# Order of keys, state tiles, sample attention and first branches in a hybrid mixer layer on eight cores

## Chip, cores and metric

The kernel runs on 8 cores of one Trainium2 chip. The metric is the device time of the slowest core in microseconds (us). Cores 0 to 3 and 4 to 7 are the two dies. Engines: TensorE (PE), VectorE (DVE), ScalarE (ACT), GpSimd (POOL) and SyncE (SP, which only issues DMAs).

## The reference

One layer of a hybrid decoder: x is normalised, projected by w_in, and goes through three gated branches whose sum is projected by w_out, normalised again and added to x. Prompt: 4 x 2048 tokens; samples: 128 x 8 tokens, each with its own state.

```python
def mixer_layer(x, start, pool_buf, C0, n0, m0, mem_k, mem_v, ...):
    h = rmsnorm(x, g_pre)
    pv, pz, q, k, v, o, z, ig, fg, cq, cz, ga, gb, gc = split(h @ w_in)
    p, new_buf = pool_mixer(pv, pool_buf, start)          # trailing means of 2, 4, 8, 16 tokens minus the token
    ya = (grouped(p, w_pool_grp) * pool_scale * silu(pz)) @ w_br_pool
    hb, C, n, m = mlstm(q, k, v, ig + b_i, fg + b_f, C0, n0, m0)
    yb = (sigmoid(o) * hb * silu(z)) @ w_br_mlstm
    yc = (cross_attn(cq, mem_k, mem_v) * silu(cz)) @ w_br_mem
    merged = sigmoid(ga) * ya + sigmoid(gb) * yb + sigmoid(gc) * yc
    return x + rmsnorm(merged @ w_out, g_post), new_buf, C, n, m

def mlstm_chunk_step(carry, inp):                         # chunk of 128 tokens, 4 heads of 512
    s = einsum('bhtd,bhsd->bhts', q, k) * dw
    num = einsum('bhts,bhsd->bhtd', s, v) + inter_w * einsum('bhvk,bhtk->bhtv', C0, q)
    h = num / max(abs(den), exp(-m))
    C_new = decay * C0 + einsum('bhs,bhsv,bhsk->bhvk', w, v, k)
```

The outputs are y for prompt and samples and all new states; C of the samples alone is 128 x 4 x 512 x 512 floats read and written.

## The kernel before

Each core takes half a prompt sequence (1024 tokens, 8 row tiles of 128) and 16 samples (128 tokens, the ninth tile). A core with the second half also needs the mLSTM state after the first half, so every core computes keys and values of 1024 "prefix" tokens as well (8 tiles, normalised once, stored to the DRAM tensor hps and loaded back into three buffers hp).

Stages: start (x tiles 0 to 18 are scaled by `stats` and transposed by `norm`; between them the projections `cq`, `cz`, `kt`, `vm` and the gates); the mLSTM part with four heads; the pool part; the branches; the output projection.

`schedule()` writes out one list of steps by hand, and every engine walks that same list and picks its own part. A **group** is a projection of 16 matmuls into one PSUM bank: `k`, `v`, `o`, `z` (nine row tiles each, 512 columns), `q` (twelve groups of 384 columns), `kp`, `vp` (eight prefix tiles each, 512 columns), in the end `pv`, `pz`, `grp`. Between groups stand side steps:

- `sc`, `nrm`, `at`, `av`: cross attention of prompt tiles; the output row goes from yTa to the DRAM tensor yin (semaphore s_yc, on SP).
- `sK`, `sV` (8 each), `sa`, `so`, `sy`: sample attention with 32 cached KV tiles, loaded by `kvl` steps on GpSimd. It holds two banks, so TensorE's ring of banks is 5 instead of 6 wide from sK 0 to sV 7.
- `fa`, `fn`: state of the prefix (TensorE), evicted to Cst by VectorE, cast to Cb by ScalarE.
- `kT`, `S`, `X`, `ym` for each of 8 own chunks, in the zone of each head (z groups and what follows them), one X every two groups. In `X` TensorE computes the row output num (which reads Cb), the denominator, and four state updates U. VectorE then does the small denominator operations (L1361 to L1368), four sums into Cst (L1374), and the row output `by` (L1384). `ym` transposes by.
- `preA`, `preB`, `preC`, 16 times (`cast`, `unit`), `post` per head: the state of the samples in 64 tiles of 1 MB. C0f is loaded by SP (three buffers), cast to C0b by ScalarE (L996), used by TensorE in `unit` (L762, and four products C0 in ring banks at L768), updated by VectorE (L1431), stored by SP; the load of tile u + 2 is issued at unit u, once the store of tile u - 1 has landed.

The list `jobs` sets these paced steps: each has a gap, and when the count of groups since the last job reaches the gap, it is put behind the group.

Order of groups before: kp and k of head 0, then per head (k for heads 1 to 3), vp, v, q, o, z, and in the zone kp of the next head. Weights are in eight slots W; GpSimd loads them in the order of `wkeys`, each when the group that used the slot last is done, in the same queue as the KV tiles. k and v (2 MB in bf16 each) alternate with the four q pieces, o and z.

ScalarE issues the hp loads behind the eviction of each kp and vp group (`hp_load`, L838). VectorE's normalising step `stats` needs x and gbc, for the memory tiles 9 and 10 gmb. In the branches, step br(fb, b, tg) is a gate group and a branch group; b = 0 is pool, 1 mLSTM (reads yTm), 2 attention (reads yTc), in the order BORDER = (0, 2, 1). yTc and yTm are loaded by SP at the step `ld`. In the last column block, SP waits for each store of y before it loads the x tile that reuses its buffer (L1689).

Of the kernel before, what the change touches and what calls it, by code (L numbers as in the profile page):

```python
# [30 lines left out]
def schedule():  # L31
# [18 lines left out]
    jobs = [(2.0, "first", [("kvl", n) for n in range(4)])]  # L50
    for p in range(8):
        jobs.append((3.6, None, [("sK", p)] + [("kvl", n) for n in (2 * p + 4, 2 * p + 5) if n < 8 or n >= 12] + [("sx",)] * (p == 7)))
    jobs.append((2.0, None, [("sa",)]))
    for p in range(8):
        jobs.append((3.6, None, [("sV", p)] + [("kvl", n) for n in (2 * p + 20, 2 * p + 21) if n < 32] + [("so",)] * (p == 7)))
    jobs.append((2.0, None, [("sy",)]))
    for h in range(4):
        jobs += [(1.0, ("q", h, 3, 2), [("preA", h)]), (1.0, None, [("preB", h)]), (1.0, None, [("preC", h)])]
        for r in range(4):
            for kc in range(4):  # L60
                jobs += [(1.45, None, [("cast", h, r, kc)]), (2.0, None, [("unit", h, r, kc)] + [("fin", h)] * (r == 3 and kc == 3))]
        jobs.append((2.0, None, [("post", h)]))
    due = 0.0

    def group(g, *sides):
# [4 lines left out]
        if jobs and due >= jobs[0][0]:  # L70
            gap, after, what = jobs[0]
            if after is None or after == "first" or after in s:
# [14 lines left out]
    first = [("kp", 0, ch) for ch in range(8)] + [("k", 0, i) for i in range(NT)]  # L87
    for n, g in enumerate(first):
        group(g, *side.get(n, []))
    tail = side.get(17, []) + [("kvl", n) for n in range(8, 12)]  # L90

    late = {}
    for h in range(4):
        if h:
            for i in range(NT):
                group(("k", h, i), *late.get(i, []))
        body = [("vp", h, ch) for ch in range(8)] + [("v", h, i) for i in range(NT)]
        body += [("q", h, dc, tg) for dc in range(4) for tg in range(3)] + [("o", h, i) for i in range(NT)]
        sides = {}
        for kc in range(4):  # L100
            sides.setdefault(8 + kc, []).append(("fa", h, kc))
        sides.setdefault(12, []).append(("fn", h))
        if h == 0:
            sides.setdefault(0, []).extend(tail)
# [3 lines left out]
        if h < 3:  # L108
            zone += [("kp", h + 1, ch) for ch in range(8)]
# [19 lines left out]
        late = {n - len(zone): x for n, x in sides.items()}  # L129
# [7 lines left out]
    for fb in range(16):  # L137
        for b in BORDER:
            for tg in range(3):
                s.append(("br", fb, b, tg))  # L140
# [5 lines left out]
    return s  # L146

# [14 lines left out]
def build():  # L162
# [27 lines left out]
    with ExitStack() as es:  # L190
# [63 lines left out]
        KV = [at_("KV%d" % i, (8192 if i < 4 else 45056) + 4096 * i, [128, 2048], BF16) for i in range(8)]  # L254
# [28 lines left out]
        acc = [at_("acc%d" % i, 114688 + 1536 * i, [128, TG], F32) for i in range(3)]  # L283
# [17 lines left out]
        s_qx = sem("qx"); s_kv = sems("kv", 8); s_kvu = sem("kv_used"); s_so = sem("sample_out")  # L301
# [8 lines left out]
        s_xr = sems("xr", 5); s_osq = sem("osq"); s_ost = sem("ost"); s_ors = sem("ors"); s_og = sem("og"); s_yo = sems("y_out", 5); s_ylast = sem("y_last")  # L310
# [33 lines left out]
        for fb in range(16):  # L344
            for b in BORDER:
                wkeys += [(BRANCHES[b][2], fb), (BRANCHES[b][0], fb)]
# [56 lines left out]
        def kv_place(n):  # L403

            return (n % 4, 16 * (n // 4 + 1)) if n < 8 else (4 + n % 4, 16 * (n // 4 - 1))
# [39 lines left out]
        with nc.Block() as block:  # L445

            @block.tensor
            def _(pe):
# [54 lines left out]
                for at, step in enumerate(steps):  # L503
# [150 lines left out]
                    elif kind == "kp" or kind == "vp":  # L654
                        _, h, ch = step
                        n = h * 16 + ch + (8 if kind == "vp" else 0)
# [168 lines left out]
            def _(act):  # L825
# [10 lines left out]
                def hp_load(n):  # L836
                    if n < 64:
# [3 lines left out]
                act.dma_start(out=call[:], in_=c_all).then_inc(s_csp, 16)  # L841
                act.dma_start(out=gmb[:], in_=g_mem.partition_broadcast(128)).then_inc(s_gbm, 16)
                act.dma_start(out=n0Tf[:], in_=snT).then_inc(s_n0t, 16)
                nkv = nbs = nout = 0
                bs_user = []
                for step in steps:
# [82 lines left out]
                    elif kind == "kp":  # L929
# [4 lines left out]
                        hp_load(h * 16 + ch + 3)  # L934
                    elif kind == "vp":
# [4 lines left out]
                        hp_load(h * 16 + 8 + ch + 3)  # L940
# [117 lines left out]
            def _(dve):  # L1058
# [166 lines left out]
                nout = 0  # L1225
                for step in steps:
# [127 lines left out]
                    elif kind == "X":  # L1354
# [14 lines left out]
                        for kc in range(4):  # L1369
                            b = bank(("U", h, i, kc))  # L1370
                            dve.wait_ge(*full(("U", h, i, kc)))
                            dve.wait_ge(*drained(("U", h, i - 1, kc) if i else ("fa", h, kc)))
                            dve.wait_ge(s_cb, 4 * u + kc + 1)
                            dve.scalar_tensor_tensor(out=Cst[:, kc, :], in0=Cst[:, kc, :], scalar=dall[:, ch, h:h + 1], in1=ps[b][:],  # L1374
                                                     op0=ALU.mult, op1=ALU.add).then_inc(s_drn[b], 1)
# [6 lines left out]
                        elif h:  # L1382
                            dve.wait_ge(*full(("ym", h - 1, 6 + i)))
                        dve.scalar_tensor_tensor(out=by[i % 2][:], in0=ps[b][:], scalar=rr_[:, 1:2], in1=oz_of(h, i),  # L1384
                                                 op0=ALU.mult, op1=ALU.mult).then_inc(s_drn[b], 1)
                    elif kind == "state":
# [69 lines left out]
                    elif kind == "br":  # L1456
# [10 lines left out]
                        n = (fb * 3 + pos) * 3 + tg  # L1467
                        dve.wait_ge(*full(key))
                        dve.wait_ge(*drained(("g", fb, bi, tg)))
                        if pos == 0:  # L1470
                            if fb:
                                dve.wait_ge(s_mg, (fb - 1) * 3 + tg + 1)
                            dve.tensor_tensor(out=acc[tg][:], in0=ps[b][:, 0:TG], in1=bs[n % 3][:], op=ALU.mult).then_inc(s_drn[b], 1)  # L1473
                        else:
                            q = fb * 6 + (pos - 1) * 3 + tg
# [332 lines left out]
```

## Time and profile before

| | us |
|---|---|
| median of 3 runs | 2449.3 (2436.22 to 2772.9) |
| the profiled execution | 2446.92, span of its slowest core 2445.4 |
| spans of the eight cores | 2401.0 to 2445.4 |
| TensorE busy | 2207.8 (90%) |
| VectorE busy | 798.2 (33%) |
| ScalarE busy | 616.4 (25%) |
| DMA | 374.04 MB, 153 GB/s |

The span runs from the first to the last instruction of a core. TensorE waits where its queue's next instruction needs a semaphore; the profile names the one that came last. The granted clock is the share of 2.4 GHz that TensorE was given; its mean is 0.957 on this core.

### The profile page before, as it was taken

What the parts mean: (1) busy time and instruction counts of PE and PEld (TensorE: products, weight loads), DVE (VectorE), ACT (ScalarE), POOL (GpSimd) and SP (SyncE); (2) the same over time, 40 slices, a digit from 0 to 9 for tenths busy, and PEclk for the clock granted to TensorE, in tenths of its full rate; (3) what the DMA queues carried; (4) which work ended last, traced back from release to release, by engine and by line L of the source; (5) the groups of instructions that cost most, each with busy time, mean ns of one, the idle gap of its engine ahead of it and who ended that gap; (6) DMA issues with size and microseconds to landing.
All of it is one profiled execution on the core that took longest, in us unless ns stands there. A gap on an engine that the chain in (4) does not pass through costs nothing.

```text
span 2445.4 us, 37065 instructions; the slowest of 8 cores (2401.0 to 2445.4 us)
## 1 busy us (share of the span) xinstructions
PE 2207.8 (90%) x13338; PEld 1172.1 (48%) x13338; DVE 798.2 (33%) x1575; ACT 616.4 (25%) x1004; POOL 117.5 (5%) x216
## 2 busy tenths in 40 slices
PE   3997779988899898999889996988999999999997
PEld 2664444544344343444434443544666666666543
DVE  3322421124233352334514255672222222222225
ACT  3353321033221342224422253321111111111122
POOL 0100000100000000000000000000000000000000
PEclk9998899999999899999999998999999999999999
DMA  9889756845657666594885856977344434434546
GB/s 258 199 176 184 172 114 126 140 78 163 199 191 213 173 171 193 184 239 127 222 211 153 234 126 147 253 212 202 57 73 70 68 64 72 73 57 74 131 94 224
DMA packets 89297, 374.04 MB, mean 153 GB/s; under 512 B 10770, under 2 KB 18706, under 8 KB 67474
## 3 DMA queue, kind: packets, MB, share of 16 engines
q0 software_dynamic: 38976, 135.45, 34.2%
q1 hardware_dynamic: 40210, 199.52, 24.1%
q10 hardware_dynamic: 9936, 36.70, 4.3%
q8 instruction: 114, 1.87, 0.3%
q14 instruction: 61, 0.50, 0.1%
HBM read 412.23 MB, written 95.29 MB: 208 GB/s over the span
## 4 chain that ended last, share of the span: by engine, by line
PE 76%; DMA 14%; DVE 4%; issue 3%; ACT 1%; SPq 0%; DVEq 0%; POOL 0%; ACTq 0%; POOLq 0%
PE ps L469 72%; DMA s_hp<-hps 4%; DMA s_C0f<-sC 3%; DMA s_hist<-spT 1%; DMA s_xt<-xm 1%; PE ps L476 1%; DVE s_gbc L1374 1%; DMA s_yTm<-yin 1%; DMA s_KV<-ckT 1%; PE ps L768 1%; DMA s_n<-sn 1%; DVE s_sA L1191 1%; PE ps L635 1%; PE ps L762 1%; DVE s_C0f L1431 1%
## 5 line engine op out<-in xcount | busy, mean ns | idle before, releaser
L469 PE MATMUL ps<-s_hT,s_W 128*128 128x384 bf16 x4608 | 804.2, 331 | 11.7 <-DVE s_hT L1244 6.6
L469 PEld LDWEIGHTS ps<-s_hT,s_W 128*128 128x128 bf16 x4608 | 453.2, 99 | 321.9 <-issue 39.6
L469 PE MATMUL ps<-s_W,s_hT 128*128 128x512 bf16 x2304 | 523.8, 384 | 15.3 <-DVE s_by L1384 15.3
L469 PEld LDWEIGHTS ps<-s_W,s_hT 128*128 128x128 bf16 x2304 | 223.3, 99 | 286.9 <-issue 38.2
L469 PE MATMUL ps<-s_W,s_hp 128*128 128x512 bf16 x1024 | 253.4, 407 | 49.6 <-DMA s_hp<-hps 46.2
L1431 DVE SCALAR_TENSOR_TENSOR s_C0f<-s_C0f,s_dsall,ps 128x512 f32<-128x512 f32 x256 | 174.6, 742 | 277.1 <-PE ps L768 276.7
L834 ACT ACTIVATE s_bs<-ps 128x384 bf16<-128x384 f32 x144 | 70.7, 491 | 558.5 <-PE ps L469 558.5
L469 PEld LDWEIGHTS ps<-s_W,s_hp 128*128 128x128 bf16 x1024 | 102.9, 103 | 188.2 <-issue 92.2
L1479 DVE TENSOR_TENSOR s_bt<-ps,s_bs 128x384 f32<-128x384 f32 x96 | 53.5, 557 | 336.0 <-PE ps L469 336.0
L996 ACT CAST s_C0b<-s_C0f 128x2048 bf16<-128x2048 f32 x64 | 121.2, 1894 | 154.7 <-DMA s_C0f<-sC 154.6
L1514 POOL DMA_DIRECT2D s_W<-w_in x112 | 62.9, 564 | 1750.5 <-PE ps L469 1652.1
L469 PE MATMUL ps<-s_yTm,s_W 128*128 128x384 bf16 x768 | 134.7, 329 | 9.0 <-DMA s_yTm<-yin 9.0
L469 PE MATMUL ps<-s_W,s_MG 128*128 128x512 bf16 x576 | 124.5, 379 | 1.8 <-DVE s_MG L1486 1.8
L1062 DVE CAST s_R<-ps 128x512 bf16<-128x512 f32 (+2 forms) x80 | 46.7, 584 | 219.1 <-PE ps L469 219.1
L469 PEld LDWEIGHTS ps<-s_yTm,s_W 128*128 128x128 bf16 x768 | 75.7, 99 | 60.3 <-issue 11.6
L469 PEld LDWEIGHTS ps<-s_W,s_MG 128*128 128x128 bf16 x576 | 56.3, 98 | 69.9 <-issue 2.1
L1374 DVE SCALAR_TENSOR_TENSOR s_gbc<-s_gbc,s_dall,ps 128x512 f32<-128x512 f32 x128 | 87.1, 742 | 2.4
L981 ACT ACTIVATE s_Cb<-s_gbc,s_dall 128x512 bf16<-128x512 f32 x112 | 75.5, 722 | 21.8 <-DVE s_gbc L1374 21.8
L834 ACT ACTIVATE s_R<-ps 128x512 bf16<-128x512 f32 x64 | 38.2, 597 | 153.7 <-PE ps L469 153.7
L1473 DVE TENSOR_TENSOR s_acc<-ps,s_bs 128x384 f32<-128x384 f32 x48 | 26.7, 557 | 148.4 <-PE ps L469 145.6
L469 PE MATMUL ps<-s_yTp,s_W 128*128 128x384 bf16 x384 | 70.2, 326 | 0.0
L469 PE MATMUL ps<-s_yTc,s_W 128*128 128x384 bf16 x384 | 70.2, 326 | 0.0
(236 smaller groups left out, 1465.9 us busy)
## 6 DMA issues: line engine op xcount, KB each, us to landing
s_C0f<-sC SPq DMA_DIRECT2D x64, 1024.0 KB, 10.3
Cs<-s_C0f SPq DMA_DIRECT2D x64, 1024.0 KB, 6.2
s_W<-w_in POOLq DMA_DIRECT2D x96, 512.0 KB, 8.1
s_W<-w_in POOLq DMA_DIRECT2D x16, 2048.0 KB, 23.6
s_hp<-hps ACTq DMA_DIRECT2D x64, 512.0 KB, 9.8
s_xt<-xm SPq DMA_DIRECT2D x9, 1024.0 KB, 17.7
s_xt<-xp SPq DMA_DIRECT2D x8, 1024.0 KB, 6.6
s_KV<-ckT POOLq DMA_DIRECT2D x16, 512.0 KB, 15.2
```

The costliest lines, as they stand in the source:

```text
L469: ins = pe.matmul(out, lhsT=lhs[n], rhs=rhs[n], start=(n == 0), stop=(n == len(lhs) - 1))
L476: ins = pe.transpose(out=out[0:a.shape[1], c:c + a.shape[0]], in_=a, identity=ident[0:a.shape[0], 0:a.shape[0]])
L635: ins = pe.matmul(ps[bk][32 * g:32 * g + 32, hh * 256:(hh + 1) * 256], lhsT=qx[:, k, j, :], rhs=KV[kv_place(n0_ + q)[0]][:, c0:c0 + 256], ...
L834: act.activation(out=dst, in_=ps[b][:] if src is None else src, func=func, scale=scale).then_inc(s_drn[b], 1)
L981: act.activation(out=Cb[:, kc, :], in_=Cst[:, kc, :], func=AF.Copy, scale=dall[:, 9 + i, h:h + 1]).then_inc(s_cb, 1)
L996: act.copy(out=C0b[u % 2][:], in_=C0f[u % 3][:]).then_inc(s_c0b, 1)
L1062: dve.tensor_copy(out=dst, in_=ps[b][:] if src is None else src).then_inc(s_drn[b], 1)
L1374: dve.scalar_tensor_tensor(out=Cst[:, kc, :], in0=Cst[:, kc, :], scalar=dall[:, ch, h:h + 1], in1=ps[b][:], op0=ALU.mult, op1=ALU.add).the ...
L1431: dve.scalar_tensor_tensor(out=C0f[u % 3][:, g, :], in0=C0f[u % 3][:, g, :], scalar=dsall[:, 4 * g + r, h:h + 1], in1=ps[b][:], op0=ALU.mu ...
L1473: dve.tensor_tensor(out=acc[tg][:], in0=ps[b][:, 0:TG], in1=bs[n % 3][:], op=ALU.mult).then_inc(s_drn[b], 1)
L1479: dve.tensor_tensor(out=bt2[q % 2][:], in0=ps[b][:, 0:TG], in1=bs[n % 3][:], op=ALU.mult).then_inc(s_drn[b], 1)
L1514: pool.dma_start(out=dst, in_=src).then_inc(s_W[wslot[k]], 16)
```

## The change

1. Groups: head 0 starts with its nine k groups; in each head kp and vp alternate over one hp tile (`n = h * 8 + ch`, 32 hp loads instead of 64); the zones of heads 0 to 2 end with the k groups of the next head.
2. `X` on VectorE: `by` ahead of the four sums into Cst.
3. KV: nine buffers instead of eight (five in the second ring), tiles 8 to 12 loaded together, behind a wait for the eight stored rows (s_yc); the job after sK 3 has a gap of 6.6 groups instead of 3.6. The gap from a cast is 1.4 instead of 1.45.
4. Branches: (0, pool), (0, attention), (1, pool), (1, attention), (0, mLSTM), (1, mLSTM), then as before; three more acc tiles; weights in that order.
5. Start: call, gmb and n0T are issued by SP behind x tile 8 instead of first by ScalarE; the first two weight pieces wait for x tiles 0 and 1.
6. End: x tiles 5 to 8 are loaded by GpSimd.

```diff
-            for kc in range(4):
-                jobs += [(1.45, None, [("cast", h, r, kc)]), ...
+                jobs += [(1.4, None, [("cast", h, r, kc)]), ...
...
+        jobs.append((6.6 if p == 4 else 3.6, None, [("sK", p)] + kv_after(p) + [("sx",)] * (p == 7)))
...
-    first = [("kp", 0, ch) for ch in range(8)] + [("k", 0, i) for i in range(NT)]
-        body = [("vp", h, ch) for ch in range(8)] + [("v", h, i) for i in range(NT)]
+        if h == 0:
             for i in range(NT):
+                group(("k", 0, i), *side.pop(i, []))
+        body = [(kind, h, ch) for ch in range(8) for kind in ("kp", "vp")] + [("v", h, i) for i in range(NT)]
...
+            sides[17 - NT] += [("kvl", n) for n in range(8, 13)]
...
-            zone += [("kp", h + 1, ch) for ch in range(8)]
+            zone += [("k", h + 1, i) for i in range(NT)]
...
+def kv_after(p):
+    if p < 2:
+        return [("kvl", n) for n in (2 * p + 4, 2 * p + 5)]
+    return [("kvl", n) for n in range(13, 32) if (n - 5) // 2 == p]
+
+def branch_order():
+    first = [(0, 0), (0, 2), (1, 0), (1, 2), (0, 1), (1, 1)]
+    return first + [(fb, b) for fb in range(2, 16) for b in BORDER]
...
                         evac(step, kpp[:, ch, :])
-                        hp_load(h * 16 + ch + 3)
...
                         evac(step, vpp(ch), scale=wsc[:, ch, h:h + 1])
-                        hp_load(h * 16 + 8 + ch + 3)
+                        hp_load(h * 8 + ch + 3)
...
                         dve.reciprocal(out=rr_[:, 1:2], in_=rr_[:, 0:1]).then_inc(s_rr, 1)
-                        for kc in range(4):
-                            ... (the four sums into Cst)
                         dve.wait_ge(s_rr, u + 1)
...
                         dve.scalar_tensor_tensor(out=by[i % 2][:], in0=ps[b][:], scalar=rr_[:, 1:2], in1=oz_of(h, i), ...
+                        for kc in range(4):
+                            ... (the four sums into Cst)
...
+                pool.wait_ge(s_xt[0], 16)
                 w_load(queue.pop(0))
+                pool.wait_ge(s_xt[1], 16)
                 w_load(queue.pop(0))
...
                         elif n == 8:
                             pool.wait_ge(*full(("av", 7, 1)))
+                            pool.wait_ge(s_yc, 16 * 8)
...
+                    elif kind == "out" and step[1] == 3 and step[2] < 4:
+                        pool.wait_ge(s_yo[i], 16)
+                        pool.dma_start(out=xr[i][0][0], in_=xm[(i + 5) * 128:(i + 6) * 128, :]).then_inc(s_xlate[i], 16)
...
+                        if t == 4:
+                            sp.dma_start(out=gmb[:], in_=g_mem.partition_broadcast(128)).then_inc(s_gbm, 16)
+                            sp.dma_start(out=call[:], in_=c_all).then_inc(s_csp, 16)
+                            sp.dma_start(out=n0Tf[:], in_=snT).then_inc(s_n0t, 16)
```

## Rows read from the trace of the kernel before

**Rows 1.** The page: busy us (share) and instructions of each engine.

```profile
PE 2207.8 (90%) x13338; PEld 1172.1 (48%) x13338; DVE 798.2 (33%) x1575; ACT 616.4 (25%) x1004; POOL 117.5 (5%) x216
```

**Rows 2.** Waits of TensorE over the span: total us, times, longest us.

```profile
PE ps L469 <- DMA s_hp<-hps: 46.2, 13, 15.9
...
PE ps L762 <- ACT s_C0b L996: 23.3, 8, 5.5
PE ps L469 <- DVE s_by L1384: 18.5, 6, 3.6
PE ps L768 <- DVE s_by L1384: 17.9, 6, 3.0
PE ps L635 <- DMA s_KV<-ckT: 17.8, 1, 17.8
...
PE ps L476 <- DVE s_by L1384: 6.2, 7, 3.2
```

**Rows 3.** Timeline of TensorE, vp of head 1: start, us, what [idle before].

```profile
665.34 6.25 PE L469 MATMUL ps<-s_W,s_hp 128*128 128x512 bf16 x16 [5.69 <-DMA s_hp<-hps]
...
684.00 3.61 PE L469 MATMUL ps<-s_W,s_hp 128*128 128x512 bf16 x16 [0.63 <-DMA s_hp<-hps]
```

**Rows 4.** Waits of TensorE in 640 to 700, 950 to 1000, 1250 to 1300.

```profile
PE ps L469 <- DMA s_hp<-hps: 9.2, 4, 5.7
...
PE ps L469 <- DMA s_hp<-hps: 9.4, 3, 5.7
...
PE ps L469 <- DMA s_hp<-hps: 10.3, 3, 4.4
```

**Rows 5.** Chain that ended last, output projection (36 groups): start, us, what.

```profile
2306.13 124.49 PE ps L469 x576
```

**Rows 6.** The same chain, vp of head 2.

```profile
962.54 21.43 DMA s_hp<-hps
```

**Rows 7.** Timelines of GpSimd and TensorE before the first group; landings of W, 195 to 300.

```profile
218.67 0.75 POOL L1514 DMA_DIRECT2D s_W<-w_in  x1 [22.09 <-PE ps L469]
...
240.61 5.29 PE L469 MATMUL ps<-s_W,s_hp 128*128 128x512 bf16 x16 [15.95 <-DMA s_hp<-hps]
...
DMA to landing us min/median/max: 20.1/20.5/32.3
```

**Rows 8.** DMA issues in 345 to 347 and 372 to 374: KB each, median us to landing.

```profile
s_KV<-ckT POOLq DMA_DIRECT2D x3, 512.0 KB, 23.5
...
s_KV<-ckT POOLq DMA_DIRECT2D x2, 512.0 KB, 8.7
```

**Rows 9.** Timeline of VectorE in X of head 1.

```profile
821.54 2.72 DVE L1374 SCALAR_TENSOR_TENSOR s_gbc<-s_gbc,s_dall,ps 128x512 f32<-128x512 f32 x4
824.18 0.74 DVE L1384 SCALAR_TENSOR_TENSOR s_by<-ps,s_rr_,s_R 128x512 bf16<-128x512 f32 x1
```

**Rows 10.** Waits of TensorE in 500 to 570, the ring of five banks.

```profile
PE ps L469 <- DVE s_by L1384: 12.1, 4, 3.6
```

**Rows 11.** Timeline of TensorE, a unit behind X in head 1, and the next group.

```profile
825.07 0.83 PE L768 MATMUL ps<-s_Rs,s_kj 32*128 32x512 bf16 x3 [2.99 <-DVE s_by L1384]
825.84 6.23 PE L469 MATMUL ps<-s_W,s_hT 128*128 128x512 bf16 x16
```

**Rows 12.** Timelines of ScalarE and TensorE: Cb casts and the next X.

```profile
881.99 2.70 ACT L981 ACTIVATE s_Cb<-s_gbc,s_dall 128x512 bf16<-128x512 f32 x4 [0.79 <-DVE s_gbc L1374]
...
889.92 1.03 PE L469 MATMUL ps<-s_Cb,s_R 128*128 128x512 bf16 x4
```

**Rows 13.** Timeline of TensorE, first mLSTM branch.

```profile
1704.11 4.84 PE L469 MATMUL ps<-s_yTm,s_W 128*128 128x384 bf16 x16 [8.96 <-DMA s_yTm<-yin]
```

**Rows 14.** Chain that ended last, from the start: start, us, what.

```profile
2.44 30.64 DMA s_xt<-xm
```

**Rows 15.** Stretch 13 to 20: busy us of each engine, granted clock, DMA share, GB/s.

```profile
13.00:20.00 7.00, 1.08 (x11) 1.11 (x12) 2.51 (x2) 3.57 (x5) 0.00 (x0) 1.00 1.01 254
```

**Rows 16.** DMA issues in 730 to 745, the q part of head 1: median us to landing.

```profile
s_C0f<-sC SPq DMA_DIRECT2D x1, 1024.0 KB, 18.9
```

More of the change, by code:

```diff
@@ L60, in schedule @@
             for kc in range(4):
-                jobs += [(1.45, None, [("cast", h, r, kc)]), (2.0, None, [("unit", h, r, kc)] + [("fin", h)] * (r == 3 and kc == 3))]
+                jobs += [(1.4, None, [("cast", h, r, kc)]), (2.0, None, [("unit", h, r, kc)] + [("fin", h)] * (r == 3 and kc == 3))]
         jobs.append((2.0, None, [("post", h)]))
@@ L71, in group @@
             gap, after, what = jobs[0]
-            if after is None or after == "first" or after in s:
+            if after is None or after in s:
                 s.extend(what)
@@ L128, in schedule @@
                     s.append(parts.pop(0))
-        late = {n - len(zone): x for n, x in sides.items()}
+        assert not sides
     for gap, after, what in jobs:
@@ L136, in schedule @@
     s.append(("ld",))
[L137 to L140, printed above, removed]
+    s += [("br", fb, b, tg) for fb, b in branch_order() for tg in range(3)]
     s += [("out", cb, i) for cb in range(2) for i in range(NT)] + [("out", 2, i) for i in range(5)]
@@ L253, in build @@
         C0f = [at_("C0f%d" % i, (61440, 69632, 113408)[i], [128, 4, 512], F32) for i in range(3)]
-        KV = [at_("KV%d" % i, (8192 if i < 4 else 45056) + 4096 * i, [128, 2048], BF16) for i in range(8)]
+        KV = [at_("KV%d" % i, 102912 if i == 8 else (8192 if i < 4 else 45056) + 4096 * i, [128, 2048], BF16) for i in range(9)]
         Cb = at_("Cb", 77824, [128, 4, 512], BF16)
@@ L282, in build @@
         bt2 = [at_("bt%d" % i, 73728 + 1536 * i, [128, TG], F32) for i in range(2)]
-        acc = [at_("acc%d" % i, 114688 + 1536 * i, [128, TG], F32) for i in range(3)]
+        acc = [at_("acc%d" % i, (114688 if i < 3 else 105472) + 1536 * i, [128, TG], F32) for i in range(6)]
         bs = [at_("bs%d" % i, 119296 + 768 * i, [128, TG], BF16) for i in range(3)]
@@ L343, in build @@
                 wkeys += [("pz", 2 * n - 2), ("pz", 2 * n - 1)]
-        for fb in range(16):
-            for b in BORDER:
-                wkeys += [(BRANCHES[b][2], fb), (BRANCHES[b][0], fb)]
+        for fb, b in branch_order():
+            wkeys += [(BRANCHES[b][2], fb), (BRANCHES[b][0], fb)]
         wkeys += [("out", c) for c in range(4)]
@@ L836, in hp_load @@
                 def hp_load(n):
-                    if n < 64:
+                    if n < 32:
                         act.dma_start(out=hp[n % 3][:], in_=hps[n % 8]).then_inc(s_hl[n % 3], 16)
                 act.dma_start(out=gbc[:], in_=g_pre.partition_broadcast(128)).then_inc(s_gbc, 16)
-                act.dma_start(out=call[:], in_=c_all).then_inc(s_csp, 16)
-                act.dma_start(out=gmb[:], in_=g_mem.partition_broadcast(128)).then_inc(s_gbm, 16)
-                act.dma_start(out=n0Tf[:], in_=snT).then_inc(s_n0t, 16)
                 nkv = nbs = nout = 0
@@ L1225, in _ @@
                 nout = 0
+                bt_user = []
                 for step in steps:
```

66 lines of the change are left out of this document (29 added, 37 removed).

## The prediction, as it was made before the result

> **What bounds the kernel now.** I read the page's busy shares first: TensorE is busy 2207.8 us of a span of 2445.4 us [rows 1], so 238 us of idle time, and whatever matmuls lose at half clock behind it, is all that an edit of order can win. Second, who TensorE waited for [rows 2]: hp tiles 46.2 us, the row output `by` of VectorE 18.5 + 17.9 + 6.2 = 42.6 us, a cast of a state tile (C0b) 23.3 us, one KV tile 17.8 us. Third, TensorE's timeline around these waits, because a wait has an echo. After 5.69 us of idle time a group of 16 matmuls took 6.25 us, after 0.63 us it took 3.61 us [rows 3]: the granted clock falls to the lower of its two levels (1.2 and 2.4 GHz), and the group behind pays up to 2.6 us more. From group 0 of the mLSTM part to the last branch TensorE is the bound, so a wait removed there is time won unless the next one takes its place.
>
> **Own keys first, then kp and vp of one tile in turn.** Before, each hp tile is loaded twice per head and used by one group; the next load into its buffer is issued after that group's eviction, so about two groups (2 x 3.45 = 6.9 us; 36 groups of the output took 124.49 us [rows 5], 3.46 each) remain for it. In heads 1 to 3 it comes late 4, 3 and 3 times: 9.2 + 9.4 + 10.3 = 28.9 us [rows 4]. In these stretches four q weight pieces, issued when the k weights fall free, share the DMA engines. After, one load serves kp and vp: four groups (13.8 us) remain, 32 of 64 loads are gone, and the q pieces are issued only after the last kp, when the hp loads are over. The longest hp piece of the chain, 21.43 us [rows 6], was measured under the traffic that goes. Echoes: 6.25 - 3.61 for the first late group of a head, about 1.7 for a second; 12.9 over the three heads. Gain 28.9 + 12.9 = 41.8 us. Bounds: 20 (21.43 us stays now and then and half comes back) to 43. In head 0 two short hp waits (0.87 and 0.44, what the 46.2 leaves beside 15.95 and 28.9) go: 1.3.
> The first group no longer needs hp: it needs the k weights alone. TensorE began it at 240.61 after 15.95 us of idle time; the k weights were issued at 218.67 and the earlier of the two loads landed after some 20.1 to 20.5 us, at 239.1 [rows 7]. So the wait named hp is almost wholly a weight wait, and only 1.5 us go. The v weights (32.3 us to landing) are needed 10 groups later instead of 17, still after they land. For heads 1 to 3 that same lead is 10 groups with five X steps between, over 34.5 us; the cover holds.
>
> **KV tiles.** The fifth pair (sK 4) is where TensorE waited 17.8 us. Its loads are queued behind four q pieces and took 23.5 us; a pair issued alone took 8.7 us [rows 8]. After, the q pieces come later in GpSimd's queue, five KV tiles go out at once, and the step sK 4 moves three groups back (gap 6.6 after sK 3's): five groups (17.3 us) lie ahead of it, not two. Added is a wait on s_yc ahead of tile 8: the eighth output row must be stored first, and q weights, KV tiles and all later weights of GpSimd's queue stand behind it. I estimate it at 5 us, between nothing and the 8.7 us that a pair of tiles of twice the size took, and the landing of the first pair, with three tiles behind it, at 12 us, between 8.7 and 23.5. Ready after 17 us against 17.3, I leave 2 us. Gain 17.8 - 2 + 1.9 (echo) = 17.7; bounds 5 (store and landing at their slow ends) to 20.
>
> **Row output ahead of state sums.** VectorE runs four Cst updates, 2.72 us, and then `by`, 0.74 us [rows 9]. TensorE's ring has six banks (five during the sample attention): X takes num and four U banks, so the second bank taken after it (the first in a ring of five) is num's, free only after `by`. Moving `by` ahead frees num 2.72 us sooner and each U bank 0.74 us later. Two kinds:
> Plain waits (a group or a transposition): 42.6 - 17.9 = 24.7 us, four of them in the five-bank stretch, 12.1 us [rows 10]. There the group still meets num 0.9 us early three times; of the rest about 1 us stays. Gain 24.7 - 3.7 = 21.0, echoes 9.1 (six groups, 1.4 to 2.9 longer): 30.1.
> A state unit right behind X, six times, 17.9 us: its second bank is num, its third and fourth U0 and U1, the next group takes U2. Before, everything starts after `by` at 825.07 [rows 11]. After, num comes 0.4 us late and each further bank 0.5 us; the next group starts 1.3 us sooner, not 2.99. 6 x 1.3 = 7.8. Counting groups by the gaps of the list, units meet X six times after as well. Echoes of these six sum to 10.7 us now (6.23 against 3.61 is the largest [rows 11]); waits cut into pieces under 0.6 us should save half, 5.3.
> What it delays: Cst, hence Cb, by 0.74 us. ScalarE's four Cb casts end at 884.69 and X reads Cb at 889.92 [rows 12]: 5.2 us of cover, about 3.5 where pv groups replace z groups. Priced at nothing; without cover it would cost 32 x 0.74 = 24 us. Sum for this edit 30.1 + 7.8 + 5.3 = 43.2; bounds 12 and 50.
> The clock stayed high after 0.63 us of idle time [rows 3]. The Trainium skill, "TensorE: Matmul & The Clock Gate", section "What's actually happening", says that throttled is the default and that activity releases it. By that a nearly matmul-free stretch cut into small waits could still cost the clock, and the 5.3 us would be 0; the trace has no such stretch to decide it.
>
> **First branches deferred.** TensorE waited 8.96 us for yTm at 1704.11, and the next 16 matmuls took 4.84 us, against 3.61 x 384/512 = 2.7 at the higher clock [rows 13]. Four branches instead of two now lie ahead (23 us more work), so all 11.0 us go. Three more acc tiles and the weight order cost no instruction.
>
> **Start.** x tile 3 is in the chain for 30.64 us from issue [rows 14], at 254 GB/s and a DMA share of 1.01 [rows 15]. VectorE scales tile 3 ahead of the last copy that the first projection needs. gmb, call and n0Tf (1.05 + 0.39 + 0.13 MB, by their shapes) leave this stretch for a place behind x tile 8: 1.57 MB / 0.254 = 6 us. The first two weight pieces now wait for x tiles 0 and 1, but are needed only at the first projection. Bounds 0 and 9.
>
> **Late x on GpSimd.** SP no longer waits for one store before it issues the next. These waits lie behind the output matmuls, which are in the chain without a gap up to 2306.13 + 124.49 = 2430.6 [rows 5]; only the contention of the last stores, in the 14.8 us after that, can change. Nothing, bounds 0 and 2. GpSimd has no weights left to load there, so nobody is queued behind its waits.
>
> **Unchanged:** state tile waits. But the gaps of the list (1.4 for 1.45) and a faster TensorE leave their loads less time. In the q part such a load landed after 18.9 us [rows 16] while 4.8 groups of 2.6 us = 12.5 us are given (two gaps of 3.4 less the 2 from cast to unit); the q weights now also fall into the v part. I give back 8 us; bounds 0 and 30.
>
> **Sum:** 41.8 + 1.3 + 1.5 + 17.7 + 43.2 + 11.0 + 6 + 0 - 8 = 114.5 us. The profiled execution took 2446.9 us (span 2445.4 and 1.5 around it): 2446.9 - 114.5 = 2332. It stands 2.4 us under the median of the runs, 2449.3.
>
> **Rivals.**
> (a) The X chain takes the gain: Cb comes too late, 24 us on 32 X steps and echoes behind them, up to the 43.2 us, while the rest holds: 2332 + 43 = 2375. For: the delay is on every X. Against: 5.2 us of cover.
> (b) hp tiles stay late in part, and the KV wait only halves: 2332 + 20 + 10 = 2362. For: hp, C0 and KV share saturated engines (21.43 us). Against: half the loads and the q pieces are gone.
> (c) Slower: the state tiles become the bound. Place: the cast of each of 64 state tiles. A load is issued two units ahead, with 4.8 groups, 16.6 us, up to its cast. If landings everywhere reached the 18.9 us of the q part, each cast would be 2.3 us late, 147 us, and 2332 + 147 = 2479; slower than before from a mean landing of 16.6 + 114/64 = 18.4 us. For: q weights now meet these loads in the v part. Against: 16 MB less hp traffic, and TensorE waited only 23.3 us for all casts [rows 2].
> (d) The orders change the waits only in name, as most are behind traffic of the same bytes: half the sum, 2390.
>
> **Chances.** Forecast 0.62, (a) 0.09, (b) 0.16, (c) 0.04, (d) 0.09. The low end of the range takes the upper bounds of a few terms (2332 - 27); the high end reaches (a) and (b) with some of (d): 2305 to 2385. About 2% (2400 us) is what a measurement of this kernel can tell from no change. Faster than that: all of the forecast, nearly all of (a) and (b), half of (d): 0.86. Same 0.10. Slower 0.04.
>
> **What would show it.** Right: the wait for hp falls from 46.2 us to under 3, with the first group at about 234; `by` from 42.6 to under 20, with waits on the C0f or U banks of 0.5 us; KV under 5; no yTm; the first projection near 33 us. Wrong: waits for C0b over 40 us, ScalarE's casts behind the k evictions (they wait for VectorE's kp of the old head), or Cb in TensorE's waits.

## The result, and the profile after

The kernel after took 2337.96 us (median of 4 runs, 2335.38 to 2676.4). Against runs of the kernel before beside them the ratio is 0.9567, interval [0.9501, 0.9634]: of the 2449.3 us of before that is 106 us less (90 to 122). The forecast was 2332, in a range of 2305 to 2385. In some executions a few cores ran at a lower granted clock for a time (2676.4 us is one); the ratios leave them out, and profiles are compared below over a stretch that this did not touch.

The profiled execution of after took 2335.52 us, where that of before took 2446.92: 111.4 us less, and the forecast's sum was 114.5. First the page of after: its span, the busy time of each engine with its instructions, and the row of hp loads (count, KB each, median us to landing).

```profile
span 2333.6 us, 37032 instructions; the slowest of 8 cores (2303.3 to 2333.6 us)
PE 2183.9 (94%) x13338; PEld 1165.9 (50%) x13338; DVE 797.6 (34%) x1575; ACT 614.9 (26%) x1004; POOL 119.7 (5%) x220
...
s_hp<-hps ACTq DMA_DIRECT2D x32, 512.0 KB, 7.2
```

TensorE runs the same 13338 matmuls in 23.9 us less [rows 1]: that is time at the lower clock that is gone. Its idle time fell from 237.6 to 149.7 us, by 87.9. Together that is the whole 111.8 us of the two spans. TensorE's waits in after: total, times, longest.

```profile
PE ps L767 <- ACT s_C0b L997: 30.9, 9, 6.3
...
PE ps L474 <- DMA s_W<-w_in: 13.0, 1, 13.0
PE ps L474 <- DVE s_rr_ L1367: 8.5, 1, 8.5
PE ps L474 <- ACT s_aTt L834: 8.2, 1, 8.2
...
PE ps L474 <- DVE s_by L1379: 6.4, 7, 1.2
...
PE ps L773 <- DVE s_gbc L1386: 4.3, 15, 0.3
PE ps L773 <- DVE s_by L1379: 4.1, 7, 0.6
```

Beside [rows 2]: hp (46.2 us), the KV tile (17.8) and the transposes behind the output row (6.2, of which 0.9 stayed) are gone from the head of the list. Behind `by` 42.6 us have become 6.4 + 4.1 + 0.9 = 11.4, plus 4.3 + 1.7 behind single sums (s_gbc). The wait for C0b rose from 23.3 to 30.9. What was called a wait for hp at the first group now bears the name that the prediction gave it, the weights (13.0).

Two places of TensorE's timeline cut the span of after in three; the same two rows of before are in [rows 7] (240.61) and [rows 5] (2306.13).

```profile
32.26 6.82 PE L474 MATMUL ps<-s_hT,s_W 128*128 128x384 bf16 x32 [4.84 <-DVE s_hT L1246]
...
230.31 5.04 PE L474 MATMUL ps<-s_W,s_hT 128*128 128x512 bf16 x16 [13.01 <-DMA s_W<-w_in]
...
2198.30 124.48 PE L474 MATMUL ps<-s_W,s_MG 128*128 128x512 bf16 x576 [1.78 <-DVE s_MG L1488]
```

| stretch (slowest core) | before | after | gained | terms of the forecast |
|---|---|---|---|---|
| start to the first group | 240.6 | 230.3 | 10.3 | 6 + 1.5 = 7.5 |
| first group to the output projection | 2065.5 | 1968.0 | 97.5 | 41.8 + 1.3 + 17.7 + 43.2 + 11.0 - 8 = 107.0 |
| output projection to the end | 139.3 | 135.3 | 4.0 | 0 |

That the sum came out within 3 us is luck: three errors offset, 6.8 us too little at the two ends, 9.5 too much in the middle. The experiments are about these, and about which part of the change earned what. "First group to end" below is the span less the start of the first group, on the slowest core: 2204.8 for before, 2103.3 for after. The cores of one execution differ in it (2077.4 to 2105.9 in after), so a table behind the experiments gives the median of the eight cores too.

### The profile page after: what moved, and what is told of

Its sections match the earlier page's. It is cut to its first block, busy times and chain, and to the rows that moved or that the text cites. A ratio compares the mean times of both kernels' runs of the same rounds, so it can differ in the third digit from the quotient of the medians.

```text
span 2333.6 us, 37032 instructions; the slowest of 8 cores (2303.3 to 2333.6 us)
## 1 busy us (share of the span) xinstructions
PE 2183.9 (94%) x13338; PEld 1165.9 (50%) x13338; DVE 797.6 (34%) x1575; ACT 614.9 (26%) x1004; POOL 119.7 (5%) x220
## 4 chain that ended last, share of the span: by engine, by line
PE 80%; DMA 8%; DVE 6%; issue 3%; ACT 2%; DVEq 1%; SPq 0%; POOL 0%; ACTq 0%; POOLq 0%
PE ps L474 76%; DMA s_C0f<-sC 4%; DMA s_hist<-spT 1%; PE ps L481 1%; DVE s_sA L1192 1%; DVE s_gbc L1386 1%; DMA s_xt<-xm 1%; DVE s_C0f L1433 1%; DMA mv<-s_kvf 1%; ACT s_C0b L997 1%; PE ps L773 1%; PE ps L640 1%; ACT s_Cb L982 1%; PE ps L767 1%; DVE s_pT L1197 0%
## 5 line engine op out<-in xcount | busy, mean ns | idle before, releaser
L474 PE MATMUL ps<-s_W,s_hT 128*128 128x512 bf16 x2304 | 531.1, 387 | 22.5 <-DMA s_W<-w_in 13.0
L474 PE MATMUL ps<-s_W,s_hp 128*128 128x512 bf16 x1024 | 225.6, 379 | 0.0
```

Of the source, the lines that this page charges most:

```text
L474: ins = pe.matmul(out, lhsT=lhs[n], rhs=rhs[n], start=(n == 0), stop=(n == len(lhs) - 1))
```

## The experiments

**After, once more, and with the sums first again.** A second run of the same kernel, beside one in which only the order of `by` and the sums is put back.

> The changed kernel once more, beside the others of this series, as their reference. Expected 2335 us, 0.95 to 0.96 of before.

The ratio was 0.9622 [0.9504, 0.9739], a little above the 0.95 to 0.96 expected, with the first ratio inside its interval: the result stands. In the second kernel the order is that of before again:

```diff
+                        for kc in range(4):
+                            ... (the four sums into Cst)
                         dve.wait_ge(s_rr, u + 1)
...
-                        for kc in range(4):
-                            ... (the four sums into Cst)
```

> The changed kernel with VectorE's four Cst sums put back ahead of the row output by. My theory (the freed bank of num is worth 43 us, bounds 12 and 50): waits of TensorE for by rise from 11.4 us back to 35 to 45 us, with the lower clock level behind them, and the time is 2335 + 43 = 2378 us. Rival (the X chain had taken part of the gain, as Cb came 0.74 us later each time): the time rises by under 20 us, to at most 2355 us, and the waits for Cb or for the casts shrink.

Measured 0.9776 [0.9686, 0.9865]. TensorE's waits:

```profile
PE ps L767 <- ACT s_C0b L997: 33.4, 9, 7.4
...
PE ps L474 <- DVE s_by L1386: 23.3, 7, 3.6
PE ps L773 <- DVE s_by L1386: 20.9, 7, 3.0
```

With 5.8 at the transposes that is 50.0 us against 11.4, and first group to end took 2404.6 - 257.9 = 2146.7, 43.4 more than after. The term said 43.2. Rival (a) said that the 0.74 us later sums starve the X chain through Cb. TensorE waits for Cb on no core of before, of after or of this kernel. The C0b of the list above is another tile, that of the samples' state; each of after's seven waits of over 2 us for it lies behind a cast that started when its C0f load landed, and they did not shrink when the sums came earlier. So rival (a) does nothing.

**Before, with the row output first.** The same edit from the other side.

> The kernel before with only VectorE's order in X changed (by ahead of the four Cst sums). By the prediction this part alone is worth 43 us: waits for by fall from 42.6 to under 16 us, 2447 - 43 = 2404 us. Rival: part of it is lost in other waits (hp tiles and state tiles come in their own time), and the time falls by less than 30 us while the waits for hp or C0b grow.

Measured 0.9887 [0.9853, 0.9922]; first group to end 2408.8 - 239.0 = 2169.8, 35.0 less than before. The waits:

```profile
PE ps L469 <- DMA s_hp<-hps: 44.9, 14, 15.4
...
PE ps L635 <- DMA s_KV<-ckT: 17.5, 1, 17.5
...
PE ps L469 <- DVE s_by L1377: 4.0, 6, 1.2
PE ps L768 <- DVE s_gbc L1384: 3.7, 13, 0.3
PE ps L768 <- DVE s_by L1377: 3.5, 6, 0.6
```

The `by` waits fall as they do in after, but 8 us less are won alone than are lost when it is put back: the edit is worth 35 to 43 us, and the ratio's 28 us (19 to 36) says the lower end for it alone. Most of the difference is the echo of the units right behind X. Made alone, the edit saved little of it (six places on each core, 9.8 to 12.8 us of echo over the cores of before, 7.3 to 11.3 here; the slowest cores, 10.7 and 11.3). Undone in after it costs more, as there are seven such places (12.8 to 15.7 us, against 5.9 to 12.2). The edit does not touch hp and KV, and their waits stay, so those parts of the change are separate.

**After, with each hp tile loaded twice.** 64 loads again, each used by one group, and the q weights still late.

```diff
-                        n = h * 8 + ch
+                        n = h * 16 + 2 * ch + (kind == "vp")
...
-                    if n < 32:
+                    if n < 64:
...
```

> The changed kernel, but each hp tile is loaded twice again, once for kp and once for vp (64 loads, each used by one group, two groups of lead). The q weights still come after the last kp. Theory A (the lead of two groups and the doubled loads were the cause of the late hp tiles): TensorE waits 20 us or more for hp in heads 1 to 3 and the time is about 2335 + 40 = 2375 us. Theory B (the four q weight pieces in the same stretch were the cause): hp waits stay under 8 us and the time is 2335 to 2345 us.

Measured 0.9768 [0.9677, 0.9859], first group to end 2375.3 - 231.9 = 2143.4: 40.1 more than after. TensorE's waits, and then the loads' row of the page:

```profile
PE ps L474 <- DMA s_hp<-hps: 34.1, 13, 4.2
```

```profile
s_hp<-hps ACTq DMA_DIRECT2D x64, 512.0 KB, 7.3
```

That is the size of the hp term (41.8 + 1.3), but it is not the same loss: after's order runs sixteen hp groups on end, each needing its own load here, where before had eight. It also does not say why the tiles were late before. Two more kernels bear on that.

**Before, with the q weights behind the last vp.** The second load of each tile stays, its rival traffic goes.

```diff
-                    while queue and max(wstep[k] for k in wbefore[queue[0]]) <= at:
+                    while queue and max([wstep[k] for k in wbefore[queue[0]]] + ([steps.index(("vp", queue[0][1], 7))] if queue[0][0] == "q" else [])) <= at:
...
```

> The kernel before with one edit: GpSimd issues the four q weight pieces of each head only after the last vp group has used the v weights' first pass (behind vp 7), so they no longer meet the hp loads. Group order, number of hp loads and their lead of two groups are those of before. Theory A (lead and doubled loads): hp waits in heads 1 to 3 stay over 20 us of 28.9, time within 10 us of before (2440 to 2450). Theory B (q pieces): hp waits fall from 46.2 us to about 17 us, which is the first one alone, and the time to about 2447 - 40 = 2407 us; the KV wait of 17.8 us should shrink too, as its loads no longer stand behind the q pieces, for another 10 to 15 us.

Measured 0.9895 [0.9802, 0.9989]; first group to end 2428.5 - 267.6 = 2160.9, 43.9 less than before (6.7 of it is the wait for yTm, 9.0 us on before's slowest core and 2.3 here). Waits and loads in the same two views:

```profile
PE ps L469 <- DMA s_hp<-hps: 30.7, 8, 16.6
...
PE ps L635 <- DMA s_KV<-ckT: 6.7, 1, 6.7
```

```profile
s_hp<-hps ACTq DMA_DIRECT2D x64, 512.0 KB, 7.1
```

Leaving out the first wait of each (16.6 here, 15.9 before, which is the wait for weights), the hp waits fell from 30.3 to 14.1 us with all 64 loads in place, and the median landing from 9.8 to 7.1 us. The KV wait fell too, from 17.8 to 6.7 (14.5 to 17.8 over the eight cores of before, 3.6 to 7.3 over those here). So before, more than half of the hp waits was the q pieces' traffic, though not all of them, as theory B had it. And with 64 loads and the q pieces apart, before's order keeps 14.1 us of hp waits and after's order 34.1: the order of groups sets what a doubled load costs.

**After, with hp tiles issued one tile later.** 32 loads, half the lead; two loads instead of three go out ahead of the first head.

```diff
-                        hp_load(h * 8 + ch + 3)
+                        hp_load(h * 8 + ch + 2)
...
```

> The changed kernel with its 32 hp loads, but each is issued one tile later, so that only two groups (some 6.2 us after the eviction) lie between issue and use, the lead that the kernel before had. The run with doubled loads brought 34 us of hp waits back; is it the short lead or the doubled traffic? Theory lead: a tile lands 7.2 us (median of the changed kernel) after issue, so each of 24 tiles of heads 1 to 3 is about 1 us late: 20 to 30 us of waits, 2355 to 2365 us. Theory traffic: with half the bytes tiles land faster than the lead, waits under 8 us, 2335 to 2343 us.

Again the waits of TensorE, and the loads on the page:

```profile
PE ps L474 <- DMA s_hp<-hps: 19.3, 7, 4.2
```

```profile
s_hp<-hps ACTq DMA_DIRECT2D x32, 512.0 KB, 5.9
```

Measured 0.9672 [0.9642, 0.9702], first group to end 2352.3 - 230.9 = 2121.4: 18.1 more than after. Of the 40.1 us that loading twice costs, about 18 is what a lead of two groups loses alone, at half the loads; the other 22, by difference, go with the doubled number of loads. They need not be slower loads: 64 landed in a median of 7.3 us, after's 32 in 7.2, but with 64 TensorE waited 13 times (2.6 us each on average), with 32 and the short lead 7 times (2.8). Lead, number of loads and q traffic all count: two groups of lead are 6.9 us, and the median landings measured are 5.9 to 9.8 us.

**After, with the old gap ahead of sK 4.**

```diff
-        jobs.append((6.6 if p == 4 else 3.6, None, ...
+        jobs.append((3.6, None, ...
```

> The changed kernel with the gap after sK 3 back at 3.6 groups, so two groups instead of five lie between the issue of the KV tiles 8 to 12 and sK 4. If the tiles are ready some 14 to 17 us after the last av (my theory: store of the row, then landing), TensorE waits 7 to 10 us for them and the time is 2343 to 2347 us. Rival (the move of the q weights behind these loads was enough by itself): under 3 us of wait, 2335 to 2340 us.

The wait for the KV tile came back, 8.2 us, as expected (7 to 10). But where the expectation had 2343 to 2347 us, the kernel was faster: 2328.08 us (2324.27 to 2334.3), ratio 0.9552 [0.9514, 0.959]. That interval overlaps the one of after; the four runs all lie under the four of after, and first group to end took 2324.6 - 232.2 = 2092.4, 10.9 less. The page's busy row, and TensorE's waits:

```profile
PE 2175.7 (94%) x13338; PEld 1165.1 (50%) x13338; DVE 797.8 (34%) x1575; ACT 614.5 (26%) x1004; POOL 120.0 (5%) x220
```

```profile
PE ps L767 <- ACT s_C0b L997: 25.5, 7, 9.1
...
PE ps L481 <- DVE s_by_s L1444: 8.4, 1, 8.4
...
PE ps L640 <- DMA s_KV<-ckT: 8.2, 1, 8.2
...
PE ps L474 <- DVE s_by L1379: 3.3, 5, 1.2
PE ps L773 <- DVE s_gbc L1386: 3.1, 11, 0.3
PE ps L773 <- DVE s_by L1379: 3.0, 5, 0.6
```

Busy time is 8.2 us less for the same matmuls, and idle time (2324.6 - 2175.7 = 148.9) is no more than after's 149.7, although two waits were added, 8.2 us for KV and 8.4 for the samples' row output (`by_s`). Behind `by` and single sums 6.4 + 4.1 + 4.3 = 14.8 became 9.4, C0b 30.9 became 25.5, `rr_` 8.5 became 5.3. The gap of 6.6 moves not only sK 4: every paced step behind it comes three groups later, so the ring stays at five banks for longer, and other units meet X. On every core seven units wait for `by` right behind X in after, and five here.

How much is won on balance is less sure than the 10.9 us of the slowest cores. The median core gains 5.1 us. From the first group to the output projection the median core took 1956.2 us here and 1959.7 in after, but 1955.2 and 1962.3 in two kernels below whose edits lie outside this stretch (old start, late x). Clear of that spread are the waits, the number of meetings and the busy time: 2163.6 to 2175.7 us over the cores, against 2174.9 to 2183.9 in after. So the wide gap costs at least what it hides; which of the shifted meetings costs how much is not shown.

**After, with the history loaded earlier.** TensorE waits 8.5 us once for `rr_` and 8.2 us for aTt in after. I put the first down to the late load of the history and the second to that of m0. The kernel loads the history at the third post step, and m0 (with its memset) among the first x tiles; the first half of the edit:

```diff
+                    elif step == ("post", 2):
+                        pool.wait_ge(*full(("post", 2)))
+                        pool.dma_start(out=hist[:].rearrange("p f j r -> p (f j r)"), in_=spT).then_inc(s_hist, 16)
```

> The changed kernel with two loads issued earlier: hist (pooling history, 14 us of VectorE's wait and 8.5 us of TensorE's in the first pool groups) as soon as post 2 is done instead of behind the pz weights, and the stabiliser row m0 before the memory tiles instead of in the middle of the chain of gates (8.2 us of TensorE's wait behind it). Both waits should go with their echoes: 2335 - 8.5 - 0.9 - 2.5 - 6 = some 2318 us. Rival: VectorE's pool sums and the state units fill the gap (they are late anyway there), and only one of the two gains shows: 2326 us.

Ratio 0.9549 [0.9507, 0.9591]; the profiled run took 2328.54 us, and first group to end 2326.6 - 230.4 = 2096.2, 7.1 less. The `rr_` wait is gone on every core, the aTt wait still 8.1: m0's load was not its cause, and half of this expectation failed. What aTt waits for stays open.

**Before, with the branch order alone.** `branch_order` and the six acc tiles of the change, nothing else of it.

```diff
-        for fb in range(16):
-            for b in BORDER:
-                for tg in range(3):
-                    s.append(("br", fb, b, tg))
+    s += [("br", fb, b, tg) for fb, b in branch_order() for tg in range(3)]
```

> The kernel before with one part of the change alone: the first mLSTM branches deferred (two fb of the swa and mem branches first, the two m branches after them, six accumulators). By the terms of the prediction the 9.0 us wait for yTm and its slow-clock echo go, 11.0 us: about 2436 on the scale of the profiled 2446.9, ratio to before 0.9955, and TensorE has no wait for yTm longer than 1 us. The rival: the wait only moves to a later m branch or to the weights of the reordered branches, 0 to 4 us gained, and a wait of 5 us or more shows at one of them.

Measured 0.998 [0.9945, 1.0016], which takes in both the forecast 11 us and nothing. The wait is gone, but look at it in before on every core. TensorE's wait for yTm on cores 0, 4, 6 and 7:

```profile
PE ps L469 <- DMA s_yTm<-yin: 1.3, 1, 1.3
...
PE ps L469 <- DMA s_yTm<-yin: 0.4, 1, 0.4
...
PE ps L469 <- DMA s_yTm<-yin: 6.9, 1, 6.9
...
PE ps L469 <- DMA s_yTm<-yin: 9.0, 1, 9.0
```

On the other four it was 0.5 to 3.4. The 9.0 us belong to one core, which by them was the slowest of that execution (2445.4 us; the next took 2432.3). On the slower core of each of the other pairs the output projection began at 2288 to 2291 in before, and at 2281 to 2287 on the slower cores here: some 5 us. (Core 6, with its 6.9 us, began at 2291.8.) The term of 11.0 was a fact of the profiled execution, and what a median gains by it is about half or less.

**After, with the old start.** The three constants go first on ScalarE's queue again, and the first two weight pieces wait for nothing.

```diff
-                pool.wait_ge(s_xt[0], 16)
                 w_load(queue.pop(0))
-                pool.wait_ge(s_xt[1], 16)
                 w_load(queue.pop(0))
...
```

> The kernel after with the start of before (the small constants loaded ahead of the first tile, the first weight DMAs held behind the first two tiles of x). My theory: the first projection begins at about 39 us again in place of 32.3, and all behind it moves with it: 6 to 7 us slower than after, about 2342. The rival: part of it is taken back by the later first group, whose wait for its weights (13.0 us after) gets shorter because it is bounded by the same weight queue, so that less than 3 us is lost.

(The text on record has the weights the wrong way round: it is the new start that holds them behind the first two x tiles. The kernel run has the start of before.)

TensorE's timeline, first projection and first group:

```profile
39.62 6.93 PE L474 MATMUL ps<-s_hT,s_W 128*128 128x384 bf16 x32 [4.04 <-DVE s_hT L1249]
...
238.50 6.42 PE L474 MATMUL ps<-s_W,s_hT 128*128 128x512 bf16 x16 [13.64 <-DMA s_W<-w_in]
```

The first projection is 7.4 us later than after's, the first group 8.2, and nothing of it is taken back at the weights (13.6 against 13.0 us of wait). Ratio 0.9644 [0.958, 0.9707]. The run undoes two things together, the place of the constants and the wait of the first weights for x tiles 0 and 1; which of them earned how much is not separated.

**After, with the late x back on SyncE.**

```diff
+                        if 1 <= i < 5:
+                            sp.wait_ge(s_yo[i - 1], 16)
+                            sp.dma_start(out=xr[i - 1][0][0], in_=xm[(i + 4) * 128:(i + 5) * 128, :]).then_inc(s_xlate[i - 1], 16)
```

> The kernel after with the four late x loads back on SyncE's queue. My theory: nothing, within 2 us of after, since the outputs that they stand ahead of in the queue are not waited for before the end. The rival: SyncE's queue, which waits for the output before each of them, holds back loads behind it, and 3 us or more are lost, shown as a wait of TensorE or VectorE in the output stage.

Ratio 0.9647 [0.9614, 0.968], where within 2 us of after was expected. The time from the start of the output projection to a core's end has a median of 139.6 us over the eight cores here, 140.7 in before, 135.7 in after. SyncE's queue and the last landings say why. First this kernel over its last 23 us, then after over its last 21: the queue in the timeline, and in a second fence the issues with KB each and the median us to landing.

```profile
2326.13 0.33 SPq L1698 DMA_DIRECT2D s_hT<-xm  x1
2326.55 0.38 SPq L1703 DMA_DIRECT2D y<-s_hT  x1
2327.02 0.38 SPq L1703 DMA_DIRECT2D y<-s_xr  x1
2327.49 7.17 SPq L1703 DMA_DIRECT2D y<-s_hT  x4
```

```profile
y<-s_hT SPq DMA_DIRECT2D x2, 512.0 KB, 9.2
...
y<-s_hT ACTq DMA_DIRECT2D x1, 512.0 KB, 7.9
```

After:

```profile
2312.82 0.33 SPq L1704 DMA_DIRECT2D y<-s_hT  x1
2314.02 0.33 SPq L1704 DMA_DIRECT2D y<-s_xr  x1
2317.83 10.72 SPq L1704 DMA_DIRECT2D y<-s_hT  x4
```

```profile
y<-s_hT SPq DMA_DIRECT2D x2, 512.0 KB, 3.5
...
y<-s_hT ACTq DMA_DIRECT2D x1, 512.0 KB, 3.9
```

On SyncE each load waits for a store to land, and the finished rows behind it in the queue pile up: they are issued in a bunch, and the last halves of rows, which nothing can hide, land in 7.9 to 9.2 us (medians) instead of 3.5 to 3.9. That accounts for the 4 us. The rival was right about the 3 us or more, but the loss is in the landings, not in a wait of an engine. The rest of this kernel's distance to after (its slowest core began the output projection 5.5 us later) lies ahead of the part that was edited; the median over the cores is 1.8 us apart there, and I leave it as spread.

**A combination.** After with the small gap and the earlier history (m0 untouched).

```diff
-        jobs.append((6.6 if p == 4 else 3.6, None, ...
+        jobs.append((3.6, None, ...
...
+                    elif step == ("post", 2):
```

> The kernel after with two edits that each gained alone: the gap ahead of the fourth tile of keys and values 3.6 in place of 6.6, and the history loaded earlier. If the gap costs by the order of paced steps and the history by its own 8.5 us wait, the two are apart in time and add: 10.9 + 7.1 = 18 below after's 2335.5 by the stretches, about 2318 to 2321, ratio to before about 0.951, with no rr_ wait over 6 us, two waits of 1.2 us or fewer of the group projection on its ring of five, and the keys-and-values wait of 8. If both gains are the same slack seen twice, the time stays at 2328 like either alone.

The page:

```profile
span 2320.7 us, 37032 instructions; the slowest of 8 cores (2303.3 to 2320.7 us)
PE 2173.9 (94%) x13338; PEld 1164.2 (50%) x13338; DVE 798.3 (34%) x1575; ACT 615.5 (27%) x1004; POOL 119.6 (5%) x220
```

The profiled run took 2322.62 us, 12.9 less than after's, and first group to end 2320.7 - 232.2 = 2088.5, 14.8 less, where the two edits alone gave 10.9 and 7.1 (median core: 12.6, with 5.1 and 7.9 alone). Ratio 0.9543 [0.9507, 0.958], not to be told from either edit alone. The `rr_` wait is gone, the `by_s` wait of 8.4 us that came with the small gap stays. The two gains mostly add in the trace; this is the fastest version measured, ahead of after by half a per cent in the profiled runs, which the ratios do not separate.

**Slowest core and median core.** First group to end, us less (-) or more (+) than the kernel that was edited:

| run | slowest core | median of eight |
|---|---|---|
| after, against before | -101.5 | -92.6 |
| after, sums first | +43.4 | +47.2 |
| before, row output first | -35.0 | -32.5 |
| after, hp twice | +40.1 | +29.7 |
| before, q weights late | -43.9 | -41.0 |
| after, hp one tile later | +18.1 | +16.6 |
| after, small gap | -10.9 | -5.1 |
| after, earlier history | -7.1 | -7.9 |
| after, small gap and earlier history | -14.8 | -12.6 |

## Why the prediction was right or wrong, by its steps

- **hp tiles, 41.8 + 1.3:** right in direction, and no hp wait is left on any core. The size is supported but not measured by itself: 40.1 us come back when each tile is loaded twice (29.7 on the median core), in an order in which more groups need a load on end. The reasons it named all count: in after's order lead 18 us, doubled loads 22, and in the old order the q pieces more than half of the waits.
- **First group, 1.5, and start, 6:** 7.5 against 10.3. That the wait named hp was a wait for weights was right (13.0 us now stand at s_W). The start was mis-sized low, 7.0 us at the first projection (39.22 to 32.26), 7.4 when undone; at the first group the old start alone costs 8.2 us, and the other 2.1, by difference, are the step without hp.
- **KV tile, 17.7:** the step that failed is "the step sK 4 moves three groups back", which was taken to cost nothing. The tiles were ready about when it said (6.9 us of groups and 8.2 of wait make 15.1, against 17), and no KV wait is left, so the 17.8 us did go. But a wider gap delays every paced step behind it. Without it waits of 5.1 to 8.5 us for KV return on every core, and the kernel is still no slower: 10.9 us are won on balance on the slowest core, 5.1 on the median one. So the gap itself costs 8.2 + 10.9 = 19.1 us by the slowest core, some 12 by the median one (6.9 + 5.1), more than the wait that it hides. The small-gap kernel, with the new order of loads, still has 9.6 us less of this wait than before.
- **by first, 43.2:** 43.4 us when undone in after, 35.0 when made alone in before. Waits under 20 us were forecast, 11.4 (17.4 with single sums) came. A second step failed here, the echo of the units behind X. Six such meetings were forecast, of whose echo half would be saved, 5.3 us; seven came. Two of them:

```profile
770.97 0.37 PE L773 MATMUL ps<-s_Rs,s_kj 32*128 32x512 bf16 x1 [0.61 <-DVE s_by L1379]
771.62 0.37 PE L773 MATMUL ps<-s_Rs,s_kj 32*128 32x512 bf16 x1 [0.28 <-DVE s_gbc L1386]
772.28 0.37 PE L773 MATMUL ps<-s_Rs,s_kj 32*128 32x512 bf16 x1 [0.29 <-DVE s_gbc L1386]
772.94 5.08 PE L474 MATMUL ps<-s_W,s_hT 128*128 128x512 bf16 x16 [0.29 <-DVE s_gbc L1386]
...
1082.23 0.37 PE L773 MATMUL ps<-s_Rs,s_kj 32*128 32x512 bf16 x1 [0.61 <-DVE s_by L1379]
...
1084.20 6.45 PE L474 MATMUL ps<-s_W,s_hT 128*128 128x512 bf16 x16
```

  These are after's rows where before had [rows 11]. At the first place the waits are 1.47 us in place of 2.99, 1.5 less where 1.3 was worked out, and the group took 5.08 us instead of 6.23, so the clock still fell. On this core it fell in five of the seven places, and 9.2 us of echo stand against 10.7 in before, so 1.5 us were saved and not 5.3. Over the eight cores it fell in 38 of 56 places, 3 to 6 per core, with 5.9 to 12.2 us of echo (before: in all 48, 9.8 to 12.8). The Trainium skill, "TensorE: Matmul & The Clock Gate", section "What's actually happening", says that throttled is the default and that activity releases it. By that rule all of the echo would have stayed; the trace is nearer to it than to the half, but in 18 of the 56 places the clock held. The 9.1 us of echoes behind plain waits were put down to six groups; before's timeline gives them for five, and 2.0 for a sixth, and behind after's plain waits in the ring of five the groups took 3.61 us, so this part was, if anything, priced low.
- **First branches deferred, 11.0:** the wait went on every core, but the term was mis-sized: 9.0 us was the wait of one core in one execution. About 5 us is what other cores and the ratio allow.
- **Late x, 0 (bounds 0 and 2):** mis-sized, 4.0 us. The step did say that only the contention of the last stores can change; with bunched stores the last landings took 7.9 to 9.2 us against 3.5 to 3.9, and the bound of 2 was too narrow.
- **State tiles, -8:** C0b waits rose by 7.6 us. The reason given, less lead and later q weights, was not tested by itself. That they are 25.5 with the small gap proves little, as the cores of after alone range from 15.0 to 31.9.
- **Rivals:** (a) fell with the sums-first run and with the lack of any wait for Cb, (b) with the wait table, (c) with 30.9 us of C0b waits where it had 147, (d) with the two by-order runs, in which the gain is the wait.

## What to carry to other kernels

Where the bounding engine's steps are paced by a hand-written list, price a gap by everything behind it: here a wait of 5 to 8 us was hidden by a gap that cost more than that, 12 to 19 us. Before a wait is counted as gain, read it on every core; one core can own it and be the slowest by it. And loads queued behind stores that wait to land bunch the last stores, where nothing hides them: give such loads another queue.

## What the runs showed of the hardware

- A 512 KB load took a median of 9.8 us to land with q weights beside 64 loads, 7.3 and 7.1 with 64 loads and the weights apart, 7.2 with 32 loads (after), and 5.9 with 32 loads issued later. Taking the weights away shortened it; halving the number of loads, by itself, did not. A lead of 6.9 us is on the edge of all of these.
- A 512 KB store on SyncE's queue at the end landed in a median of 3.5 us when the stores were issued apart, in 9.2 when they were issued in a bunch behind a 1 MB load.
- Waits of about 0.61, 0.28, 0.29 and 0.29 us, with 0.37 us of matmul between them, cost the higher clock in five of seven places on after's slowest core (38 of 56 over the eight cores), where a single wait of 1.17 to 1.24 us in the ring of five did not in three of three (the next 16 matmuls took 3.61 us each time). The single waits of 2.99 us in the same place of before cost it in 48 of 48.
